# Residual stage of a hybrid decoder step: x turned during the out projection, second 1/rms applied where up rows leave PSUM, squares summed by TensorE

## The chip, the cores and the metric

The kernel runs on one core of a Trainium2 chip. The metric is the device time of one execution in microseconds (us). A core has TensorE (matmuls, PE in the profile; its weight loads are PEld), VectorE (DVE), ScalarE (ACT), GpSimd (POOL) and SyncE (SP), which here issues most transfers from HBM. Engines run their own programs in order and wait for each other by semaphores.

## The reference, cut to what matters

One layer step for 320 token rows (256 of a prompt, 64 of a sample group of 8 x 8), model width 2048, f32. After three mixing branches the layer ends with

```python
def rmsnorm(x, g):
    y = xf * lax.rsqrt(jnp.mean(xf * xf, axis=-1, keepdims=True) + RMS_EPS)
    return y * g

mix = jnp.sum(gates * br, axis=2) @ p['w_out']          # the out projection, 2048 x 2048
h = x + rmsnorm(mix, p['g_post_mix'])
f, conv_new = conv_ffn(rmsnorm(h, p['g_pre_ffn']), conv_prev, ...)
y = h + rmsnorm(f, p['g_post_ffn'])

def conv_ffn(h, conv_prev, w_up, conv_w, conv_b, w_down):
    up = h @ w_up                                        # 2048 x 11264: 5632 gate, 5632 value columns
    ext = jnp.concatenate([conv_prev, up], axis=1)
    conv = conv_b + sum(conv_w[j] * ext[:, j:j + T] for j in range(3))
    gate, val = jnp.split(conv, 2, axis=-1)
    return (jax.nn.gelu(gate) * val) @ w_down, ext[:, -2:]
```

The kernel holds activations transposed: channels on the 128 partitions, the 320 tokens along the free dimension. An rmsnorm needs the sum of squares over channels, so a sum over 16 channel blocks and over partitions.

## The kernel before

**Weights as units.** Every weight matrix is read in units of 1 MB (a tile `raw` of 128 x 2048). ScalarE rounds it to fp32r (`hi`, L209), VectorE subtracts (`lo = raw - hi`, L216), and TensorE multiplies three times, hi x hi, hi x lo and lo x hi (`three`, L225 to L227), because activations are split the same way (`ah`/`al`, `bh`/`bl`). `raw`, `hi` and `lo` have two buffers each. So the `hi` and `lo` of unit u+2 can be made only when TensorE has finished unit u, and they must be there when it finishes unit u+1. A unit of w_out or w_up covers 8 of the 16 channel blocks for two output tiles of 128 channels: 2 x 8 x 3 = 48 matmuls of 320 columns. Two units make a group, which completes two PSUM tiles; tile t lies in bank t mod 4, and banks 4 to 7 serve other work.

**Order of work.** Nothing is scheduled at run time: each engine's program is a list written by hand. In VectorE's program `lo(UF + n)` is the `lo` of unit UF+n+2; in ScalarE's, `his(UF + n, m)` is the `hi` of units UF+n+2 on. UF is the first unit of the channel mixer (FFN).

**Out projection** (`out_pe`, `out_act`, `out_dve`): 16 units in a loop. ScalarE squares each finished tile (L1519) and copies it from PSUM to `mo` (L1551), VectorE adds the squares up (L1524).

**Residual stage** (`res_pe`, `res_act`, `res_dve`). A matmul with a matrix of ones sums the squares over the partitions (L1602); VectorE scales the mean (L1593), ScalarE takes the root (L1580), VectorE the reciprocal (L1595): the first 1/rms. For each of 16 blocks k TensorE turns three pieces of x (`x_transposes`, L424), VectorE scales `mo` by gain and 1/rms (L1645) and adds the turned x out of PSUM (L1648): this is h, in `mix`. ScalarE squares h (L1576), VectorE reduces the squares (L1585, L1588), the ones matmul and the root follow again, then VectorE scales h by gain and second 1/rms (L1658), ScalarE rounds to `ah` (L1634), VectorE subtracts to `al` (L1653). TensorE also turns the convolution state (11 transposes, L1678), and ScalarE copies it out (L1638).

**FFN.** 8 up units (one chunk of gate and value), then `for` 10 turns of 12 units: 4 up units, 4 down units of the chunk before, 4 up units; at the end 4 down units. ScalarE's `rows` copies each finished up tile out of PSUM into `ext` in two pieces of 256 and 64 columns (L1731, L1732). VectorE's `conv` makes from such a tile the causal convolution in six instructions (L1791 to L1803). After the fourth gate tile ScalarE applies the gelu (`gate`, L1741); VectorE multiplies (`value`, L1808), both split the product into `bh`/`bl` (L1746, L1813), and the down units use it. VectorE adds the down tiles up (`down`, L1827). VectorE's list for a turn, before the change:

```python
lo(UF + 8, 1, i); conv(6); lo(UF + 9, 1, i); conv(7); value(i)
lo(UF + 10, 1, i); split(i); conv(8); lo(UF + 11, 1, i)
for g in range(4): down(g); lo(UF + 12 + g, 1, i)
lo(UF + 16, 1, i); conv(9); conv(10)
lo(UF + 17, 1, i); conv(11); lo(UF + 18, 1, i); conv(12)
lo(UF + 19, 1, i); conv(13)
```

(Arguments of `conv` and `down` are cut.) In ScalarE's list `gate()` and then `rows` stand ahead of the `hi` of unit UF+20.

Of the kernel before, what the change touches and what calls it, by code (L numbers as in the profile page):

```python
# [23 lines left out]
P = 128  # L24
# [84 lines left out]
def hybrid_step(nc, A, O):  # L109
    ctx = ExitStack()  # L110
    with ctx:
# [1418 lines left out]

        def out_pe(pe):
            with pe.Fori(0, 4) as i:
                for g in range(2):
                    pe_group(pe, U_OUT + 2 * g, T_OUT + 2 * g, ah, al_, 2, 4, 4, i, None if g else "mx_lo")

        def out_act(act, aa):

            tile_ready(act, U_OUT - 2)
            for c in range(4):

                act.wait_ge(S("gate_free"), 38 + 4 * c)
                aa.do(act.activation(ah[:, 4 * c:4 * c + 4, :], mix[:, 4 * c:4 * c + 4, :], ACT.Copy, scale=0.5), "mx_hi")
            with act.Fori(0, 4) as i:
                for g in range(2):
                    for h in range(2):
                        hi_unit(act, U_OUT + 2 * g + 2 + h, 4, i)
                    for c in range(2):
                        t = T_OUT + 2 * g + c
                        tile_ready(act, U_OUT + 2 * g + 1, 8, i, c + 1)
                        square_act(act, 2 * g + c, bank[t % 4][:, 0:T], 4, i)  # L1550
                        act.activation(mo[:, ds(4 * i + 2 * g + c, 1), :].rearrange("p k t -> p (k t)"),  # L1551
                                       bank[t % 4][:, 0:T], ACT.Copy).then_inc(S(f"tile_out{t % 4}"), 1)

        def out_dve(dve, vv):
# [7 lines left out]
            with dve.Fori(0, 4) as i:  # L1562
                for g in range(2):
                    for h in range(2):
                        lo_unit(dve, U_OUT + 2 + 2 * g + h, 4, i)
                    for c in range(2):
                        add_squares_dve(dve, 2 * g + c, 4, i)


        red_more = gs[:, 0, :]  # L1570

        def rms_squares_act(act, aa, src, sq, ready=None):
            for c in range(4):
                if ready:
                    act.wait_ge(S(ready), 4 * (c + 1))
                aa.do(act.activation(sq[:, 1280 * c:1280 * c + 1280], src[:, 1280 * c:1280 * c + 1280], ACT.Square), "rms_squares")  # L1576
# [4 lines left out]

        def rms_dve(dve, vv, n, sq):
            for c in range(4):
                dve.wait_ge(S("rms_squares"), c + 1)
                vv.do(dve.tensor_reduce(red_more if c else red, sq[:, 1280 * c:1280 * c + 1280].rearrange("p (k t) -> p t k", k=4),  # L1585
                                        AX_X, ALU.add), None)
                if c:
                    vv.do(dve.tensor_tensor(red, red, red_more, ALU.add), "rms_sum" if c == 3 else None)  # L1588
            rms_root_dve(dve, vv, n)
# [20 lines left out]
        def res_pool(pool, pp):  # L1610
# [11 lines left out]
            pool.wait_ge(S("hn_lo"), 4)  # L1622
            pp.do(pool.memset(wk[:, 0:5120], 0.0), "sum_zero")

        def res_act(act, aa):
            for t in range(4):
                act.wait_ge(S(f"tile_out{t}"), T_FFN // 4 + (1 if t < T_FFN % 4 else 0))
            act.wait_ge(S("mx_lo"), 4)
            rms_root_act(act, aa, 0)
            rms_squares_act(act, aa, mixf, wk[:, 0:5120], "h_ready")  # L1630
            rms_root_act(act, aa, 1)
            for c in range(4):
                act.wait_ge(S("hn"), 4 * (c + 1))
                aa.do(act.activation(ah[:, 4 * c:4 * c + 4, :], mo[:, 4 * c:4 * c + 4, :], ACT.Copy), "hn_hi")  # L1634
            for f in range(3):
                act.wait_ge(S("cst_ps"), f + 1)
                w = 512 if f < 2 else 384
                aa.do(act.activation(rwr[:, 5552 + 512 * f:5552 + 512 * f + w], bank[4 + f][:, 0:w], ACT.Copy), "cst_out")  # L1638

        def res_dve(dve, vv):  # L1640
# [3 lines left out]
            for k in range(KD):  # L1644
                vv.do(dve.scalar_tensor_tensor(out=mo[:, k, :], in0=mo[:, k, :], scalar=pcol("g_post_mix", k), in1=rstd,  # L1645
                                               op0=ALU.mult, op1=ALU.mult))
                dve.wait_ge(S("res_ps"), k + 1)
                vv.do(dve.tensor_tensor(mix[:, k, :], mo[:, k, :], bank[4 + k % 4][:, 0:T], ALU.add), "h_ready")  # L1648
            rms_dve(dve, vv, 1, wk[:, 0:5120])

            def lo_parts(c):
                dve.wait_ge(S("hn_hi"), c + 1)
                vv.do(dve.tensor_tensor(al_[:, 4 * c:4 * c + 4, :], mo[:, 4 * c:4 * c + 4, :], ah[:, 4 * c:4 * c + 4, :],  # L1653
                                        ALU.subtract), "hn_lo")

            for c in range(4):
                for k in range(4 * c, 4 * c + 4):
                    vv.do(dve.scalar_tensor_tensor(out=mo[:, k, :], in0=mix[:, k, :], scalar=pcol("g_pre_ffn", k), in1=rstd,  # L1658
                                                   op0=ALU.mult, op1=ALU.mult), "hn")
# [4 lines left out]
        def res_pe(pe):  # L1664
            rms_pe(pe, 0)
            pe.wait_ge(S("x2_in"), 64)
            for k in range(KD):
                if k >= 4:
                    pe.wait_ge(S("h_ready"), k - 3)
                else:  # L1670
                    pe.wait_ge(S("rms_ready_t"), 1)
                x_transposes(pe, x2_tok, k, bank[4 + k % 4]).then_inc(S("res_ps"), 1)
            pe.wait_ge(S("h_ready"), KD)
            rms_pe(pe, 1)
            pe.wait_ge(S("rms_ready_t"), 2)
            for f in range(3):
                for j in range(4 * f, min(4 * f + 4, 11)):
                    last = pe.transpose(bank[4 + f][:, 128 * (j % 4):128 * (j % 4) + 128], cst_raw[:, 128 * j:128 * j + 128], ident[:, :])  # L1678
                last.then_inc(S("cst_ps"), 1)
# [12 lines left out]
        def up_pe(pe, u, t, k=0, i=0, chunks=None):  # L1692
            for g in range(2):
                pe_group(pe, u + 2 * g, t + 2 * g, ah, al_, 2, 12 if k else 0, 24 if k else 0, i, None if g else chunks)
# [16 lines left out]
        def ffn_pe(pe):  # L1711
            up_pe(pe, UF, TF, 0, 0, "hn_lo")
# [9 lines left out]
        def ffn_act(act, aa):  # L1722
            def rows(u, t, q, g, k=0, i=0):

                tk, pk = (24, 32) if k else (0, 0)
                for c in range(2):
                    l, b = 2 * g + c, (t + c) % 4
                    if q >= 4:
                        act.wait_ge(S("ext_free"), lin(q + c - 3, 8 if k else 0, i))
                    tile_ready(act, u, pk, i, c + 1)  # L1730
                    act.activation(ext[:, l, 2:2 + TP], bank[b][:, 0:TP], ACT.Copy)  # L1731
                    act.activation(smp_c(ext)[:, l, :, 2:2 + TB], bank[b][:, TP:T].rearrange("p (b t) -> p b t", b=NB),  # L1732
                                   ACT.Copy).then_inc(S(f"tile_out{b}"), 1)

# [45 lines left out]
        def ffn_dve(dve, vv):  # L1780
            def conv(t, q, k=0, i=0):
# [3 lines left out]
                dve.wait_ge(S(f"tile_out{t % 4}"), lin(t // 4 + 1, 6 if k else 0, i))  # L1785
# [324 lines left out]
```

## Time and profile before

| | |
|---|---|
| device time, median of 3 runs | 2814.52 us (2811.22 to 2815.51) |
| span of the profiled execution, first to last instruction | 2809.2 us |
| TensorE busy | 2484.5 us, 88% |
| VectorE busy | 1546.0 us, 55% |
| ScalarE busy | 859.9 us, 31% |
| GpSimd busy | 98.5 us, 4% |
| mean granted TensorE clock | 0.944 |

The profiled execution has no device time of its own beside its span; the 5.3 us between its span and the median of the runs lie around the first and the last instruction. The span has these parts: memory projections, w_in, mixing and the recurrence up to about 1467 us, the last branch up to 1633 us, the out projection up to 1755 us, the residual stage up to about 1811 us, the FFN up to 2773 us, and the final norm and stores. Busy shares are averages over parts with different limits.

### The profile page before, as it was taken

What the parts mean: (1) busy time and instruction counts of PE and PEld (TensorE: products, weight loads), DVE (VectorE), ACT (ScalarE), POOL (GpSimd) and SP (SyncE); (2) the same over time, 40 slices, a digit from 0 to 9 for tenths busy, and PEclk for the clock granted to TensorE, in tenths of its full rate; (3) what the DMA queues carried; (4) which work ended last, traced back from release to release, by engine and by line L of the source; (5) the groups of instructions that cost most, each with busy time, mean ns of one, the idle gap of its engine ahead of it and who ended that gap; (6) DMA issues with size and microseconds to landing.
All of it is one profiled execution on the core that took longest, in us unless ns stands there. A gap on an engine that the chain in (4) does not pass through costs nothing.

```text
span 2809.2 us, 50485 instructions
## 1 busy us (share of the span) xinstructions
PE 2484.5 (88%) x19707; PEld 2325.8 (83%) x19707; DVE 1546.0 (55%) x2210; ACT 859.9 (31%) x940; POOL 98.5 (4%) x171
## 2 busy tenths in 40 slices
PE   5999999456788998889989989599999999999976
PEld 4799999334677887777879989499999999999975
DVE  4533344513565566656663443766666666666665
ACT  4333333222222122222232333233333333333323
POOL 2000000010000000000000000000000000000001
PEclk9999999669899999999999999699999999999987
DMA  5544444244121223223235444144444444444441
GB/s 184 182 145 149 141 149 149 64 158 149 43 85 58 89 86 119 68 69 101 72 98 164 149 131 150 34 147 145 143 151 148 149 149 149 146 151 145 142 133 49
DMA packets 280233, 346.61 MB, mean 123 GB/s; under 512 B 6735, under 2 KB 240511, under 8 KB 278381
## 3 DMA queue, kind: packets, MB, share of 16 engines
q1 hardware_dynamic: 270365, 308.44, 34.5%
q0 software_dynamic: 9712, 36.30, 4.0%
q8 instruction: 103, 1.69, 0.3%
q14 instruction: 21, 0.17, 0.0%
q10 hardware_dynamic: 32, 0.01, 0.0%
HBM read 333.83 MB, written 10.89 MB: 123 GB/s over the span
## 4 chain that ended last, share of the span: by engine, by line
PE 71%; DVE 14%; issue 6%; ACT 5%; DMA 3%; DVEq 1%; POOL 1%; ACTq 0%; SPq 0%; POOLq 0%
PE bank L225 21%; PE bank L227 20%; PE bank L226 20%; PE bank L1015 5%; ACT hi L209 2%; DVE lo L216 2%; DMA work<-in_cache_mem_k 2%; DVE rw L1799 1%; DVE work L775 1%; PE bank L1384 1%; DVE q L701 1%; PE bank L424 1%; DVE rw L1797 1%; ACT rw L1741 1%; DMA raw<-in_w_in 0%
## 5 line engine op out<-in xcount | busy, mean ns | idle before, releaser
L225 PE MATMUL bank<-ah,hi 128*128 128x320 f32 x3232 | 1027.9, 318 | 45.2 <-DVE lo L216 21.1
L216 DVE TENSOR_TENSOR lo<-raw,hi 128x2048 fp32r<-128x2048 f32 x286 | 655.6, 2292 | 667.6 <-ACT hi L209 653.3
L226 PE MATMUL bank<-al,hi 128*128 128x320 f32 x3232 | 1006.5, 311 | 0.0
L227 PE MATMUL bank<-ah,lo 128*128 128x320 f32 x3232 | 1006.2, 311 | 0.0
L209 ACT ACTIVATE hi<-raw 128x2048 fp32r<-128x2048 f32 x286 | 547.6, 1915 | 1300.2 <-PE bank L227 1267.9
L225 PEld LDWEIGHTS bank<-ah,hi 128*128 128x128 f32 x3232 | 613.8, 190 | 65.9 <-issue 49.8
L226 PEld LDWEIGHTS bank<-al,hi 128*128 128x128 f32 x3232 | 614.5, 190 | 1.4 <-issue 0.2
L227 PEld LDWEIGHTS bank<-ah,lo 128*128 128x128 f32 x3232 | 614.0, 190 | 0.0
L225 PE MATMUL bank<-bh,hi 128*128 128x320 f32 x1088 | 346.9, 319 | 19.3 <-DVE bl L1814 18.5
L226 PE MATMUL bank<-bl,hi 128*128 128x320 f32 x1088 | 337.2, 310 | 0.0
L227 PE MATMUL bank<-bh,lo 128*128 128x320 f32 x1088 | 337.2, 310 | 0.0
L225 PEld LDWEIGHTS bank<-bh,hi 128*128 128x128 f32 x1088 | 205.3, 189 | 24.1 <-DVE bl L1814 18.8
L226 PEld LDWEIGHTS bank<-bl,hi 128*128 128x128 f32 x1088 | 205.5, 189 | 0.6
L227 PEld LDWEIGHTS bank<-bh,lo 128*128 128x128 f32 x1088 | 205.3, 189 | 0.0
L1015 PE MATMUL bank<-work 64*64 64x64 f32 x3616 | 174.9, 231 | 11.8 <-DVE work L775 5.2
L1015 PEld LDWEIGHTS bank<-work 64*64 64x64 f32 x3616 | 136.6, 136 | 49.8 <-issue 49.8
L1827 DVE TENSOR_TENSOR work<-work,bank 128x320 f32<-128x320 f32 x176 | 85.5, 486 | 66.9 <-PE bank L227 55.6
L1799 DVE SCALAR_TENSOR_TENSOR rw<-rw,prm 128x336 f32<-128x336 f32 x176 | 100.2, 569 | 24.0 <-DVE rw L1797 1.6
L784 DVE COPY work<-bank 128x320 f32<-128x320 f32 (+1 forms) x96 | 44.5, 464 | 79.3 <-PE bank L1015 73.4
L1015 PE MATMUL bank<-q,work 64*64 64x64 f32 x384 | 33.6, 249 | 35.1 <-DVE q L784 29.1
L225 PE MATMUL bank<-hi,ah 128*128 128x512 f32 x128 | 51.8, 405 | 10.3 <-DVE lo L216 10.3
L1015 PEld LDWEIGHTS bank<-q,work 64*64 64x64 f32 x384 | 22.3, 144 | 46.1 <-issue 46.1
(335 smaller groups left out, 1791.3 us busy)
## 6 DMA issues: line engine op xcount, KB each, us to landing
raw<-in_w_in SPq DMA_DIRECT2D x98, 1024.0 KB, 5.3
raw<-in_w_up SPq DMA_DIRECT2D x88, 1024.0 KB, 5.1
raw<-in_w_down SPq DMA_DIRECT2D x44, 1024.0 KB, 5.1
raw<-in_w_branch SPq DMA_DIRECT2D x24, 1024.0 KB, 5.5
raw<-in_w_out SPq DMA_DIRECT2D x16, 1024.0 KB, 5.4
raw<-in_w_mem_k SPq DMA_DIRECT2D x8, 1024.0 KB, 5.5
raw<-in_w_mem_v SPq DMA_DIRECT2D x8, 1024.0 KB, 5.1
work<-in_cache_mem_k POOLq DMA_DIRECT2D x8, 1024.0 KB, 5.3
```

The lines of the kernel that those rows point to most:

```text
L209: act.activation(hi[c % NS][:, :], raw[c % 2][:, :], ACT.Copy).then_inc(S("hi_done"), 1)
L216: dve.tensor_tensor(lo[c % NS][:, :], raw[c % 2][:, :], hi[c % NS][:, :], ALU.subtract)\
L225: pe.matmul(out, a_hi, b_hi, start=first, stop=False)
L226: pe.matmul(out, a_hi, b_lo, start=False, stop=False)
L227: return pe.matmul(out, a_lo, b_hi, start=False, stop=last)
L424: last = pe.transpose(out[:, 128 * t:128 * t + m], toks[t][:, 128 * k:128 * k + 128], ident[0:m, 0:m])
L701: vv.do(dve.reciprocal(sq, sq))
L775: vv.do(dve.tensor_tensor(o, a, b, op), sem)
L784: vv.do(dve.tensor_copy(o[:, 0:n], pbank(name)[:, 0:n]), "ring_out")
L1015: last = pe.matmul(out[r, :], a[r, :], b[r, :], start=start and n == 0, stop=stop and n == len(pairs) - 1, **kw)
L1799: vv.do(dve.scalar_tensor_tensor(out=o, in0=x, scalar=w, in1=o, op0=ALU.mult, op1=ALU.add), "gate_conv" if j == 2 and q % 8 == 3 else None)
L1827: dve.tensor_tensor(f, f, bank[b][:, 0:T], ALU.add).then_inc(S(f"tile_out{b}"), 1)
```

## The change

- x and the convolution state are turned in the out projection: after its eight groups TensorE makes 3, 3, 3, 3, 2, 2, 0, 0 blocks of x transposes, and the 11 of the state after the seventh. ScalarE copies them from PSUM (x into `mix`), and it applies the gain g_post_mix as it copies the projection's tiles. The loops over the 16 units are written out.
- In the residual stage VectorE works in four chunks of four blocks: `mo` x 1/rms, `mix` + `mo`, each on 128 x 1280. ScalarE makes `ah` as h x gain without the second 1/rms, VectorE `al` by one instruction per block.
- ScalarE squares h by chunks, and TensorE sums them: 16 matmuls of the ones matrix with f32 squares, in four groups of four among the matmuls of the first two up units (`first_up_pe`). The reduce, its additions and the separate scaling of h go.
- The second 1/rms is applied where up rows leave PSUM: `rows` moves from ScalarE's to VectorE's list, as two products with `rstd` (256 and 64 columns), and `conv` no longer waits for ScalarE's copy.

```diff
+        X_AFTER = [3, 3, 3, 3, 2, 2, 0, 0]
         def out_pe(pe):
+            for n in range(8):
+                pe_group(pe, U_OUT + 2 * n, T_OUT + 2 * n, ah, al_, 2, 0, 0, 0, None if n else "mx_lo")
+                if n == 0:
+                    pe.wait_ge(S("x2_in"), 64)
+                for k in range(k, k + X_AFTER[n]):
+                    if k >= 4:
+                        pe.wait_ge(S("xt_out"), k - 3)
+                    x_transposes(pe, x2_tok, k, bank[4 + k % 4]).then_inc(S("res_ps"), 1)
...
+                if n == 6:
+                    pe.wait_ge(S("xt_out"), KD)
+                    for f in range(3):
+                        for j in range(4 * f, min(4 * f + 4, 11)):
+                            last = pe.transpose(...)
+                        last.then_inc(S("cst_ps"), 1)
         def out_act(act, aa):
...
+            for n in range(8):
+                for h in range(2):
+                    hi_unit(act, u + 2 + h)
+                for f in range(3) if n == 7 else ():
...
+                    act.activation(rwr[:, 5552 + 512 * f:5552 + 512 * f + w], bank[4 + f][:, 0:w], ACT.Copy)...
+                for c in range(2):
+                    square_act(act, 2 * n + c, bank[b][:, 0:T])
+                    act.activation(mo[:, 2 * n + c, :], bank[b][:, 0:T], ACT.Copy, scale=pcol("g_post_mix", 2 * n + c))...
+                for k in range(k, k + X_AFTER[n]):
+                    act.wait_ge(S("res_ps"), k + 1)
+                    act.activation(mix[:, k, :], bank[4 + k % 4][:, 0:T], ACT.Copy).then_inc(S("xt_out"), 1)
...
         def res_act(act, aa):
             rms_root_act(act, aa, 0)
-            rms_squares_act(act, aa, mixf, wk[:, 0:5120], "h_ready")
-            rms_root_act(act, aa, 1)
             for c in range(4):
-                aa.do(act.activation(ah[:, 4 * c:4 * c + 4, :], mo[:, 4 * c:4 * c + 4, :], ACT.Copy), "hn_hi")
+                act.wait_ge(S("h_ready"), c + 1)
+                for k in range(4 * c, 4 * c + 4):
+                    act.activation(ah[:, k, :], mix[:, k, :], ACT.Copy, scale=pcol("g_pre_ffn", k)).then_inc(S("hn_hi"), 1)
+                act.activation(h_sq[:, 4 * c:4 * c + 4, :], mix[:, 4 * c:4 * c + 4, :], ACT.Square).then_inc(S("rms_squares"), 1)
         def res_dve(dve, vv):
             rms_root_dve(dve, vv, 0)
-            for k in range(KD):
-                vv.do(dve.scalar_tensor_tensor(out=mo[:, k, :], in0=mo[:, k, :], scalar=pcol("g_post_mix", k), in1=rstd, ...))
-                vv.do(dve.tensor_tensor(mix[:, k, :], mo[:, k, :], bank[4 + k % 4][:, 0:T], ALU.add), "h_ready")
-            rms_dve(dve, vv, 1, wk[:, 0:5120])
+            dve.wait_ge(S("xt_out"), KD)
             def lo_parts(c):
+                for k in range(4 * c, 4 * c + 4):
+                    dve.scalar_tensor_tensor(out=al_[:, k, :], in0=mix[:, k, :], scalar=pcol("g_pre_ffn", k), in1=ah[:, k, :],
+                                             op0=ALU.mult, op1=ALU.subtract).then_inc(S("hn_lo"), 1)
             for c in range(4):
-                for k in range(4 * c, 4 * c + 4):
-                    vv.do(dve.scalar_tensor_tensor(out=mo[:, k, :], in0=mix[:, k, :], scalar=pcol("g_pre_ffn", k), in1=rstd, ...), "hn")
+                vv.do(dve.tensor_tensor(mo[:, m, :], mo[:, m, :], bmid(rstd, 4), ALU.mult))
+                vv.do(dve.tensor_tensor(mix[:, m, :], mix[:, m, :], mo[:, m, :], ALU.add), "h_ready")
                 if c:
                     lo_parts(c - 1)
             lo_parts(3)
+        def first_up_pe(pe):
+            for h in range(2):
+                for c in range(2):
+                    for k in range(8):
+                        if c == 0 and k % 4 == 0:
+                            pe.wait_ge(S("hn_lo"), kk + 4)
+                        last = three(pe, bank[(TF + c) % 4][:, 0:T], ..., ah[:, kk, :], al_[:, kk, :], kk == 0, kk == KD - 1)
+                        if c == 0 and k % 4 == 3:
+                            pe.wait_ge(S("rms_squares"), kk // 4 + 1)
+                            for m in range(kk - 3, kk + 1):
+                                sq = pe.matmul(bank[4][:, 0:T], ones[:, :], h_sq[:, m, :], start=m == 0, stop=m == KD - 1)
...
         def ffn_act(act, aa):
-                    act.activation(ext[:, l, 2:2 + TP], bank[b][:, 0:TP], ACT.Copy)
-                    act.activation(smp_c(ext)[:, l, :, 2:2 + TB], bank[b][:, TP:T].rearrange(...), ACT.Copy).then_inc(...)
...
+            his(UF, 1)
+            rms_root_act(act, aa, 1)
+            his(UF + 1, 3)
+            gate()
+            his(UF + 4, 4)
             with aa.loop(0, NCH - 1, {"gate_act": 1, "ff_hi": 2}) as i:
+                his(UF + 8, 3, 1, i)
                 split(i)
+                his(UF + 11, 7, 1, i)
                 gate()
-                rows(UF + 17, TF + 28, 12, 0, 1, i)
                 his(UF + 18, 2, 1, i)
-                rows(UF + 19, TF + 30, 14, 1, 1, i)
         def ffn_dve(dve, vv):
+            def rows(u, t, q, k=0, i=0):
+                for c in range(2):
+                    tile_ready(dve, u, 32 if k else 0, i, c + 1)
+                    vv.do(dve.tensor_tensor(ext[:, l, 2:2 + TP], bank[b][:, 0:TP], rstd[:, 0:TP], ALU.mult))
+                    dve.tensor_tensor(smp_c(ext)[:, l, :, 2:2 + TB], bank[b][:, TP:T]..., rstd[:, TP:T]..., ALU.mult).then_inc(...)
+                    dve.wait_ge(S(f"tile_out{b}"), lin((t + c) // 4 + 1, 6 if k else 0, i))
...
                 lo(UF + 8, 1, i)
-                conv(TF + 6, 6, 1, i)
+                conv(6, 1, i)
+                conv(7, 1, i)
+                rows(UF + 9, TF + 8, 8, 1, i)
                 lo(UF + 9, 1, i)
-                conv(TF + 7, 7, 1, i)
                 value(i)
...
                 lo(UF + 16, 1, i)
-                conv(TF + 9, 9, 1, i)
-                conv(TF + 10, 10, 1, i)
+                conv(9, 1, i)
+                conv(10, 1, i)
+                rows(UF + 17, TF + 28, 12, 1, i)
                 lo(UF + 17, 1, i)
-                conv(TF + 11, 11, 1, i)
+                conv(11, 1, i)
                 lo(UF + 18, 1, i)
-                conv(TF + 28, 12, 1, i)
+                conv(12, 1, i)
+                rows(UF + 19, TF + 30, 14, 1, i)
                 lo(UF + 19, 1, i)
-                conv(TF + 29, 13, 1, i)
+                conv(13, 1, i)
```

## Rows read from the trace of the kernel before

**Rows 1.** Windows: from:to, length, busy (count) of each engine, PEclk, DMA share, GB/s.

```profile
1811.00:1815.00 4.00, 3.75 (x26) 3.65 (x26) 3.82 (x6) 1.40 (x2) 0.00 (x0) 0.97 0.02 4
80.00:130.00 50.00, 49.41 (x223) 38.30 (x224) 23.10 (x21) 16.84 (x12) 2.16 (x4) 1.00 0.56 187
```

**Rows 2.** Timeline of ScalarE around the residual stage: start, duration, instruction [idle before].

```profile
1754.76 1.91 ACT L209 ACTIVATE hi<-raw 128x2048 fp32r<-128x2048 f32 x1 [5.12 <-PE bank L227]
...
1824.03 1.92 ACT L209 ACTIVATE hi<-raw 128x2048 fp32r<-128x2048 f32 x1 [5.11 <-PE bank L227]
```

**Rows 3.** Timeline of VectorE: the first 1/rms.

```profile
1764.06 2.15 DVE L1595 RECIPROCAL small<-small 128x320 f32<-128x320 f32 x1 [1.96 <-ACT small L1580]
```

**Rows 4.** Groups by line and shape, VectorE: count, busy us, mean ns, idle before.

```profile
L1658 DVE SCALAR_TENSOR_TENSOR work<-mix,prm,small 128x320 f32<-128x320 f32 x16 | 8.8, 552 | 0.6
L1653 DVE TENSOR_TENSOR al<-work,ah 128x1280 fp32r<-128x1280 f32 x4 | 6.0, 1492 | 0.1
```

**Rows 5.** Timeline of TensorE, x turned among the memory projections' matmuls.

```profile
87.31 0.38 PE L424 MATMUL bank<-ident,work 128*128 128x128 f32 x2
...
88.40 0.50 PE L225 MATMUL bank<-hi,ah 128*128 128x512 f32 x1
88.73 0.40 PE L226 MATMUL bank<-lo,ah 128*128 128x512 f32 x1
```

**Rows 6.** Timeline of TensorE at the lower clock: the ones matmul, first up matmuls.

```profile
1760.06 1.44 PE L1602 MATMUL bank<-small,ones 128*128 128x320 f32 x2 [5.34 <-DVE small L1524]
...
1808.50 0.47 PE L225 MATMUL bank<-ah,hi 128*128 128x320 f32 x1
1808.77 0.47 PE L226 MATMUL bank<-al,hi 128*128 128x320 f32 x1
```

**Rows 7.** Timeline of ScalarE, second up half of the first turn.

```profile
1929.98 1.92 ACT L209 ACTIVATE hi<-raw 128x2048 fp32r<-128x2048 f32 x1 [5.12 <-PE bank L227]
...
1944.83 1.33 ACT L1741 ACTIVATE rw<-rw 128x1352 f32<-128x1352 f32 x1 [5.90 <-DVE rw L1799]
1946.35 0.39 ACT L1731 ACTIVATE rw<-bank 128x256 f32<-128x256 f32 x1 [0.18 <-ACT rw L1741]
...
1947.10 1.94 ACT L209 ACTIVATE hi<-raw 128x2048 fp32r<-128x2048 f32 x1
1951.10 1.92 ACT L209 ACTIVATE hi<-raw 128x2048 fp32r<-128x2048 f32 x1 [2.06 <-PE bank L227]
...
1958.93 1.92 ACT L209 ACTIVATE hi<-raw 128x2048 fp32r<-128x2048 f32 x1 [5.14 <-PE bank L227]
```

**Rows 8.** Timeline of VectorE, the same stretch.

```profile
1932.01 2.29 DVE L216 TENSOR_TENSOR lo<-raw,hi 128x2048 fp32r<-128x2048 f32 x1 [4.83 <-ACT hi L209]
...
1940.34 2.29 DVE L216 TENSOR_TENSOR lo<-raw,hi 128x2048 fp32r<-128x2048 f32 x1 [0.21 <-DVE rw L1803]
...
1949.16 2.29 DVE L216 TENSOR_TENSOR lo<-raw,hi 128x2048 fp32r<-128x2048 f32 x1 [3.73 <-ACT hi L209]
...
1954.46 2.29 DVE L216 TENSOR_TENSOR lo<-raw,hi 128x2048 fp32r<-128x2048 f32 x1 [0.21 <-DVE rw L1803]
```

**Rows 9.** Groups by line and shape, VectorE: products with one source in PSUM.

```profile
L775 DVE TENSOR_TENSOR work<-work,bank 128x256 f32<-128x256 f32 x24 | 10.1, 421 | 14.8 <-PE bank L1015 13.9
...
L775 DVE TENSOR_TENSOR q<-bank,q 128x64 f32<-128x64 f32 x24 | 5.4, 224 | 21.0 <-PE bank L1015 21.0
```

**Rows 10.** Timeline of VectorE in the first turn: gaps between instructions with waits.

```profile
1891.99 1.22 DVE L1813 TENSOR_TENSOR bl<-rw,bh 128x1024 fp32r<-128x1024 f32 x1
1893.24 0.42 DVE L1814 TENSOR_TENSOR bl<-rw,bh 128x256 fp32r<-128x256 f32 x1
...
1899.11 1.70 DVE L1827 TENSOR_TENSOR work<-work,bank 128x320 f32<-128x320 f32 x3
1901.82 0.49 DVE L1827 TENSOR_TENSOR work<-work,bank 128x320 f32<-128x320 f32 x1 [1.00 <-PE bank L227]
```

**Rows 11.** Waits of TensorE: who waited for whom, us in total, times, longest.

```profile
PE bank L225 <- DVE lo L216: 32.0, 21, 10.3
```

More of the change, by code:

```diff
@@ L1529, in start_squares_dve @@
                 dve.wait_ge(S("squares_added"), before + n + 1)
+        X_AFTER = [3, 3, 3, 3, 2, 2, 0, 0]
         def out_pe(pe):
-            with pe.Fori(0, 4) as i:
-                for g in range(2):
-                    pe_group(pe, U_OUT + 2 * g, T_OUT + 2 * g, ah, al_, 2, 4, 4, i, None if g else "mx_lo")
+            k = 0
+            for n in range(8):
[6 more added lines that the diff above has]
+                    x_transposes(pe, x2_tok, k, bank[4 + k % 4]).then_inc(S("res_ps"), 1)
+                k = k + 1 if X_AFTER[n] else k
+                if n == 6:
+                    pe.wait_ge(S("xt_out"), KD)
+                    for f in range(3):
+                        for j in range(4 * f, min(4 * f + 4, 11)):
+                            last = pe.transpose(bank[4 + f][:, 128 * (j % 4):128 * (j % 4) + 128],
+                                                cst_raw[:, 128 * j:128 * j + 128], ident[:, :])
+                        last.then_inc(S("cst_ps"), 1)
         def out_act(act, aa):
@@ L1542, in out_act @@
                 aa.do(act.activation(ah[:, 4 * c:4 * c + 4, :], mix[:, 4 * c:4 * c + 4, :], ACT.Copy, scale=0.5), "mx_hi")
[L1543 to L1552, printed above, removed]
+            k = 0
+            for n in range(8):
+                u, t = U_OUT + 2 * n, T_OUT + 2 * n
+                for h in range(2):
+                    hi_unit(act, u + 2 + h)
+                for f in range(3) if n == 7 else ():
+                    act.wait_ge(S("cst_ps"), f + 1)
+                    w = 512 if f < 2 else 384
+                    act.activation(rwr[:, 5552 + 512 * f:5552 + 512 * f + w], bank[4 + f][:, 0:w], ACT.Copy).then_inc(S("cst_out"), 1)
+                for c in range(2):
+                    b = (t + c) % 4
+                    tile_ready(act, u + 1, part=c + 1)
+                    square_act(act, 2 * n + c, bank[b][:, 0:T])
+                    act.activation(mo[:, 2 * n + c, :], bank[b][:, 0:T], ACT.Copy, scale=pcol("g_post_mix", 2 * n + c))\
+                       .then_inc(S(f"tile_out{b}"), 1)
+                if n == 0:
+                    act.wait_ge(S("mx_lo"), 4)
+                for k in range(k, k + X_AFTER[n]):
+                    act.wait_ge(S("res_ps"), k + 1)
+                    act.activation(mix[:, k, :], bank[4 + k % 4][:, 0:T], ACT.Copy).then_inc(S("xt_out"), 1)
+                k = k + 1 if X_AFTER[n] else k
         def out_dve(dve, vv):
@@ L1561, in out_dve @@
             start_squares_dve(dve, 0)
[L1562 to L1576, printed above, removed]
+            for n in range(8):
+                for h in range(2):
+                    lo_unit(dve, U_OUT + 2 + 2 * n + h)
+                for c in range(2):
+                    add_squares_dve(dve, 2 * n + c)
         def rms_root_act(act, aa, n):
@@ L1580, in rms_root_act @@
             aa.do(act.activation(rstd, rstd, ACT.Sqrt), "rms_root")
[L1582 to L1589, printed above, removed]
         def rms_root_dve(dve, vv, n):
@@ L1664, in res_pe @@
         def res_pe(pe):
+            pe.wait_ge(S("cst_out"), 3)
             rms_pe(pe, 0)
[L1666 to L1679, printed above, removed]
+        def first_up_pe(pe):
+            pe.wait_ge(S("rms_mean"), 1)
+            for h in range(2):
+                pe.wait_ge(S("lo_done"), UF + h + 1)
+                s = (UF + h) % NS
+                for c in range(2):
+                    if h == 0:
+                        bank_free(pe, TF + c)
+                    for k in range(8):
+                        kk, o = 8 * h + k, 256 * k + 128 * c
+                        if c == 0 and k % 4 == 0:
+                            pe.wait_ge(S("hn_lo"), kk + 4)
+                        last = three(pe, bank[(TF + c) % 4][:, 0:T], hi[s][:, o:o + P], lo[s][:, o:o + P],
+                                     ah[:, kk, :], al_[:, kk, :], kk == 0, kk == KD - 1)
+                        if c == 0 and k % 4 == 3:
+                            pe.wait_ge(S("rms_squares"), kk // 4 + 1)
+                            for m in range(kk - 3, kk + 1):
+                                sq = pe.matmul(bank[4][:, 0:T], ones[:, :], h_sq[:, m, :], start=m == 0, stop=m == KD - 1)
+                            if m == KD - 1:
+                                sq.then_inc(S("rms_ps"), 1)
+                    last.then_inc(S("parts"), 1)
         ext = rwr[:, 0:1352].rearrange("p (k t) -> p k t", k=4)
@@ L1690, in smp_c, with up_pe @@
             return t[:, :, TP + 2:CEXT].rearrange("p k (b t) -> p k b t", b=NB)
-        def up_pe(pe, u, t, k=0, i=0, chunks=None):
-            for g in range(2):
-                pe_group(pe, u + 2 * g, t + 2 * g, ah, al_, 2, 12 if k else 0, 24 if k else 0, i, None if g else chunks)
+        def up_pe(pe, u, t, k=0, i=0, first=0):
+            for g in range(first, 2):
+                pe_group(pe, u + 2 * g, t + 2 * g, ah, al_, 2, 12 if k else 0, 24 if k else 0, i)
         def down_pe(pe, u, t, k=0, i=0, c=0):
@@ L1711, in ffn_pe @@
         def ffn_pe(pe):
-            up_pe(pe, UF, TF, 0, 0, "hn_lo")
+            first_up_pe(pe)
+            up_pe(pe, UF, TF, first=1)
             up_pe(pe, UF + 4, TF + 4)
@@ L1722, in ffn_act @@
         def ffn_act(act, aa):
[L1723 to L1730, printed above, removed]
-                    act.activation(ext[:, l, 2:2 + TP], bank[b][:, 0:TP], ACT.Copy)
-                    act.activation(smp_c(ext)[:, l, :, 2:2 + TB], bank[b][:, TP:T].rearrange("p (b t) -> p b t", b=NB),
-                                   ACT.Copy).then_inc(S(f"tile_out{b}"), 1)
             def his(u, n, k=0, i=0):
@@ L1828, in down @@
                     dve.wait_ge(S(f"tile_out{b}"), lin(tt // 4 + 1, 6 if k else 0, i))
+            dve.wait_ge(S("ext_set"), 1)
             for u in range(8):
+                if u % 2:
+                    rows(UF + u, TF + u - 1, u - 1)
                 lo(UF + u)
+                if u == 0:
+                    rms_root_dve(dve, vv, 1)
                 if u == 1:
@@ L1835, in ffn_dve @@
                 if u in (1, 3, 5):
-                    conv(TF + u - 1, u - 1)
-                    conv(TF + u, u)
+                    conv(u - 1)
+                    conv(u)
             dve.wait_ge(S("sum_zero"), 1)
@@ L1846, in ffn_dve @@
                 split(i)
-                conv(TF + 8, 8, 1, i)
+                conv(8, 1, i)
+                rows(UF + 11, TF + 10, 10, 1, i)
                 lo(UF + 11, 1, i)
```

50 lines of the change are left out of this document (12 added, 38 removed).

## The prediction

> **What bounds the kernel now.** I read the page first (busy shares, the chain that ended last), then the windows and the timelines of the stretches that the change touches, then the waits. TensorE is the engine that the others serve, in all parts that matter here. In the out projection and the FFN it is dense: 7.04 us for a unit, since three units lie between the starts 1929.98 and 1951.10 [rows 7], so 147 ns for a matmul of 320 columns. What is lost there is short: units wait for VectorE's `lo` for 32.0 us in 21 waits over the whole program [rows 11]. The residual stage is different: the last out unit ends at 1754.76 and the second up unit at 1824.03 (the next `hi` starts the moment a unit ends) [rows 2], 69.27 us of which two units' work is 14.1. There VectorE's chain sets the end.
>
> **Added to the out projection.** TensorE has no free time in it, so what it turns there adds in full. The same helper ran earlier among dense matmuls: six transposes (two blocks) took 88.40 - 87.31 = 1.09 us, and the first matmul behind them cost 0.33 us instead of about 0.23 [rows 5]; the granted clock there was 1.00, the full 2.4 GHz [rows 1]. So 16 blocks x 0.545 = 8.7, seven restarts x 0.1 = 0.7, 11 transposes of the state x 0.18 = 2.0: **+11.4 us**. Between 9.4 (state at no cost) and 13 (each restart 0.33). ScalarE's added copies lie in its idle time (3 to 5 us before each `hi`). The three copies of the state stand behind the last `hi` and ahead of the last squares, but VectorE's additions wait there for the end of a `lo` anyway; I cost them at nothing, at most 0.5. The loops written out: nothing, since the first eight up units are written out already.
>
> **The residual stage after.** First 1/rms as now: from 1754.76 to 1766.21, the reciprocal's end [rows 3]: 11.5. VectorE then makes two chunks of h, four instructions of 128x1280, 1.49 + 0.03 each [rows 4]: 6.1; four instructions of `al` at 0.55 [rows 4]: 2.2. Then TensorE starts, and from here it is the slower: per chunk VectorE needs 3.0 + 2.2 us; TensorE has 96 matmuls and 16 sums of squares. It starts at the lower clock, 1.2 GHz, where a matmul comes every 0.27 us [rows 6]; before the change it made the first chunk's 12 so, and from about 1811 had the full clock (0.97 in the window behind) [rows 1]. I take the same: 12 x 0.27 = 3.2, 84 x 0.147 = 12.3. A sum of squares is two f32 matmuls; the two took 1.44 us at the lower clock [rows 6], 1.24 without the 0.20 by which a matmul's row outlasts its spacing (0.47, 0.27). No row has it at the full clock; scaled by 147 to 267 it is 0.6 to 0.68, with the switches between kinds: one at 1.1, 15 at 0.62, 10.4. Sum 11.5 + 6.1 + 2.2 + 3.2 + 12.3 + 10.4 = 45.7 against 69.3: **-23.6 us**. If all squares cost 1.24, -14.2; if each costs 0.53, -25.5. The second 1/rms (about 3.3 us) lies under the second unit's last 24 matmuls; its first user, `rows` of that unit, stands ahead of a `lo` that waits 2.04 for ScalarE anyway. GpSimd's memsets move with their waits and nobody waits for them. Residual stage and out projection together: **-12.2**, between -3 and -16.
>
> **The FFN.** ScalarE loses 88 pairs of copies and VectorE gets 88 pairs of products. Same shapes, one source in PSUM: 0.421 and 0.224 [rows 9]. Between the two stands a wait on itself, 0.03 (1.25 from start to start for 1.22) [rows 10]; behind them waits on computed counts, 0.12 (three additions in 1.70, so 0.605 from start to start for 0.49) [rows 10]. One `rows` is two tiles: 2 x 0.795 + 0.07 at its ends = R = **1.66 us**. Below: 1.29, with no gaps; above: 1.85, with 0.14 at each.
>
> Where does it stand? Call E16 the end of unit UF+16, 1929.98 [rows 7]. Without waiting E18, E19, E20 are 14.08, 21.12, 28.16 later.
>
> *Ahead of lo(UF+17).* It starts 10.36 after E16 now (1940.34), behind one `lo` and two `conv` [rows 8], ends at 12.65 and is needed at 14.08. With R ahead of it, it starts at 12.02 and ends at 14.31. A unit that waited ended 7.48 after its `lo` (1958.93 against 1949.16 + 2.29) [rows 7, 8], so E19 = 21.79: 0.67 lost.
>
> *The gelu.* From the start of lo(UF+17) to that of the gelu are 4.49, to ScalarE's next work 1.52 more (1946.35, which now is the `hi`, no longer `rows`) [rows 7], to the `lo` 2.06, its length 2.29, the unit 7.48: 17.84. E20 = 12.02 + 17.84 = 29.86, 1.03 more lost. Now E20 is 28.95, 0.79 lost [rows 7]: ScalarE gives back 0.75 that VectorE takes twice over.
>
> *Ahead of lo(UF+9) of the next turn.* lo(UF+18) starts at 20.09. One `lo` and one `conv` are 5.30 from start to start, with two `conv` 8.33 [rows 8]. So lo(UF+19) starts 5.30 + R later, the next lo(UF+8) 5.30, lo(UF+9) 8.33 + R: at 42.34, its unit ends 9.77 later at 52.11, against E20 + 21.12 = 50.98: 1.13 lost. In these eight up units VectorE never catches up; in the four down units it does.
>
> Sum: 10 x 0.67 + 9 x (1.03 - 0.79) + 9 x 1.13 + 0.67 for the first turn, which has no backlog = 19.7; nine, because the tenth gelu lies before the gap at the end and the first turn has no turn before it. At the end the last lo(UF+19) starts 5.26 instead of 3.36 after its unit [rows 7, 8], and the gap before the last down units grows by 1.9. **+21.6 us.** In general 10(R - 0.99) + 9(2R - 2.19) + R - 0.99 + 2.2 + R + 0.2: at R = 1.29 it is 10, at 1.85 it is 27.
>
> The Trainium skill (VectorE: DVE Perf Modes, The TRN2 errata) gives a VectorE instruction that reads PSUM 120 cycles plus one per column at 0.96 GHz. By that the products take 0.39 and 0.19, R would be 1.54 and the loss some 18 us; the shapes' own rows are higher, and I keep to them.
>
> **Total.** -12.2 + 21.6 = +9.4. The profiled execution spans 2809.2 and with the 5.3 around it stands at the median, 2814.5: **2824 us**.
>
> **Rivals.**
> 1. *VectorE's new work is hidden* in its 45% of idle time and only the residual gain counts. For it: ScalarE used to do it at no cost, and `rows` waits for TensorE as the `lo` behind it does. Against it: [rows 8] show lo(UF+17) starting 0.21 behind `conv`, with no idle time. It decides if R is below about 1.0. Then 2814.5 - 12.2 = 2802. Chance 0.15.
> 2. *The two cancel*: R near 1.3 to 1.4, because the sequencer works out its counts while VectorE is busy. Loss 10 to 13, 2813 to 2815. Chance 0.25.
> 3. *TensorE's sums of squares stay dear*: all at the lower clock's price, or the clock comes back late because VectorE feeds it in pieces. The residual gain falls to 3 and the time is 2814.5 - 3 + 21.6 = 2833. Chance 0.1.
>
> **How the numbers follow.** The forecast (R 1.5 to 1.85, gain 8 to 14) has 0.5: 2819 to 2830 for itself. About 0.2%, 5.6 us, is what this measurement can tell from no change. Slower: the forecast and rival 3, 0.6. The same: rival 2, 0.25. Faster: rival 1, 0.15. The range leaves out rival 1 and the far half of rival 3: 2808 to 2833.
>
> **What would show it.** The out projection ends 11 us later; the first up unit starts about 20 us behind the last out unit instead of some 53 [rows 2, 6]. In each turn three waits of TensorE for `lo` L216, of about 0.7, 1.0 and 1.1 us, where there was one of 0.8; turns 87.3 us long instead of 85.3. A turn that stays at 85.3 refutes the FFN part; a residual stage over 50 us refutes the other. Wrong also if turned blocks cost TensorE nothing.

## The result and the profile after

The changed kernel takes 2825.19 us (median of 15 runs, 2818.38 to 2829.41) against 2814.52 us before (median of 15, 2809.38 to 2821.97): ratio 1.0034, 95% interval 1.0026 to 1.0043, slower by 10.7 us in the medians. The forecast was 2824. The profiled execution spans 2823.2 us and took 2825.46. In every run whose span and time are both known, the time is 1.7 to 3.0 us above the span; so the 2809.2 us of the trace before belong to an execution of about 2811 to 2812, somewhat faster than the median, and not to one with 5.3 us around its span.

The best reading is by stage, from the starts of ScalarE's `hi` (TensorE's end of a unit releases it). Timeline of ScalarE after the change, answering to [rows 2]: the last branch unit, the last out unit, the first and the second up unit and the last up unit ended, then the program's last `hi`.

```profile
1638.18 1.91 ACT L209 ACTIVATE hi<-raw 128x2048 fp32r<-128x2048 f32 x1 [4.48 <-PE bank L227]
...
1771.47 1.91 ACT L209 ACTIVATE hi<-raw 128x2048 fp32r<-128x2048 f32 x1 [5.12 <-PE bank L227]
...
1805.23 1.92 ACT L209 ACTIVATE hi<-raw 128x2048 fp32r<-128x2048 f32 x1 [3.23 <-PE bank L227]
...
1816.59 1.91 ACT L209 ACTIVATE hi<-raw 128x2048 fp32r<-128x2048 f32 x1 [2.60 <-PE bank L227]
...
2732.03 1.91 ACT L209 ACTIVATE hi<-raw 128x2048 fp32r<-128x2048 f32 x1 [1.76 <-PE bank L227]
...
2768.08 1.92 ACT L209 ACTIVATE hi<-raw 128x2048 fp32r<-128x2048 f32 x1 [5.11 <-PE bank L227]
```

The same points in the trace before, beside the two of [rows 2]:

```profile
1631.74 1.91 ACT L209 ACTIVATE hi<-raw 128x2048 fp32r<-128x2048 f32 x1 [4.47 <-PE bank L227]
...
2718.46 1.91 ACT L209 ACTIVATE hi<-raw 128x2048 fp32r<-128x2048 f32 x1 [2.06 <-PE bank L227]
...
2754.12 1.92 ACT L209 ACTIVATE hi<-raw 128x2048 fp32r<-128x2048 f32 x1 [5.11 <-PE bank L227]
```

| stage, us | before | after | change | forecast |
|---|---|---|---|---|
| end of the last branch unit to that of the last out unit | 123.02 | 133.29 | +10.3 | +11.4 |
| to the second up unit's end | 69.27 | 45.12 | -24.15 | -23.6 |
| to the last up unit's end | 894.43 | 915.44 | +21.0 | +19.7 |
| to the start of the program's last `hi` | 35.66 | 36.05 | +0.4 | +1.9 |
| sum | | | +7.5 | +9.4 |

The two profiled spans differ by 14.0; the 6.4 that are left arose ahead of the out projection, where nothing was changed. In the nine kernels traced here that point lies between 1630 and 1643 us, with no order in it that would follow the changes; why it scatters is not shown. So stages are compared inside one trace and kernels by their runs. The changed stages account for 7.5 of the 10.7 us between the medians; the other 3.2 are not located.

**The residual stage.** Timeline of TensorE after: the first 1/rms, the first up matmuls, sums of squares, answering to [rows 6]. An x8 stands for four sums, since a sum in f32 is two matmuls.

```profile
1776.85 1.40 PE L1608 MATMUL bank<-small,ones 128*128 128x320 f32 x2 [5.48 <-DVE small L1524]
1791.19 0.60 PE L225 MATMUL bank<-ah,hi 128*128 128x320 f32 x1 [12.94 <-DVE al L1652]
...
1794.26 0.47 PE L227 MATMUL bank<-ah,lo 128*128 128x320 f32 x1
1794.53 3.18 PE L1685 MATMUL bank<-work,ones 128*128 128x320 f32 x8
1797.30 0.55 PE L225 MATMUL bank<-ah,hi 128*128 128x320 f32 x1
...
1799.30 2.32 PE L1685 MATMUL bank<-work,ones 128*128 128x320 f32 x8
1801.21 0.55 PE L225 MATMUL bank<-ah,hi 128*128 128x320 f32 x1
```

The first up matmul starts 19.72 us after the last out unit's end, where the prediction had 19.8. From then on TensorE waits for nobody until the second unit ends: the first four sums of squares take 2.77 us (1794.53 to 1797.30), part of them at the lower clock, and four at the full one 1.91 (1799.30 to 1801.21). Windows of the same stretch (all engines, then granted clock, DMA share, GB/s), answering to [rows 1]:

```profile
1790.00:1797.00 7.00, 5.81 (x18) 5.02 (x19) 6.93 (x10) 5.18 (x9) 0.00 (x0) 0.55 0.00 0
1797.00:1815.00 18.00, 18.00 (x103) 15.93 (x102) 9.42 (x13) 5.57 (x8) 1.92 (x1) 1.00 0.18 59
```

**The FFN.** Timelines of ScalarE and of VectorE in the second up half of the first turn, answering to [rows 7] and [rows 8].

```profile
1923.18 1.91 ACT L209 ACTIVATE hi<-raw 128x2048 fp32r<-128x2048 f32 x1 [5.13 <-PE bank L227]
1930.22 1.92 ACT L209 ACTIVATE hi<-raw 128x2048 fp32r<-128x2048 f32 x1 [5.13 <-PE bank L227]
1939.65 1.33 ACT L1739 ACTIVATE rw<-rw 128x1352 f32<-128x1352 f32 x1 [7.51 <-DVE rw L1796]
1941.17 1.91 ACT L209 ACTIVATE hi<-raw 128x2048 fp32r<-128x2048 f32 x1 [0.18 <-ACT rw L1739]
1944.85 1.91 ACT L209 ACTIVATE hi<-raw 128x2048 fp32r<-128x2048 f32 x1 [1.77 <-PE bank L227]
1952.96 1.92 ACT L209 ACTIVATE hi<-raw 128x2048 fp32r<-128x2048 f32 x1 [6.20 <-PE bank L227]
```

```profile
1925.22 2.29 DVE L216 TENSOR_TENSOR lo<-raw,hi 128x2048 fp32r<-128x2048 f32 x1 [4.83 <-ACT hi L209]
...
1933.47 0.43 DVE L1774 TENSOR_TENSOR rw<-bank,small 128x256 f32<-128x256 f32 x1
1933.93 0.23 DVE L1775 TENSOR_TENSOR rw<-bank,small 128x64 f32<-128x64 f32 x1
1934.28 0.42 DVE L1774 TENSOR_TENSOR rw<-bank,small 128x256 f32<-128x256 f32 x1
1934.74 0.23 DVE L1775 TENSOR_TENSOR rw<-bank,small 128x64 f32<-128x64 f32 x1
1935.16 2.29 DVE L216 TENSOR_TENSOR lo<-raw,hi 128x2048 fp32r<-128x2048 f32 x1 [0.19 <-DVE rw L1775]
...
1943.20 2.29 DVE L216 TENSOR_TENSOR lo<-raw,hi 128x2048 fp32r<-128x2048 f32 x1 [2.95 <-ACT hi L209]
...
1950.10 2.29 DVE L216 TENSOR_TENSOR lo<-raw,hi 128x2048 fp32r<-128x2048 f32 x1 [0.19 <-DVE rw L1775]
...
1955.84 2.29 DVE L216 TENSOR_TENSOR lo<-raw,hi 128x2048 fp32r<-128x2048 f32 x1 [0.65 <-DVE rw L1800]
```

`rows` (L1774, L1775) now stands between `conv` and `lo`. In the prediction's terms: lo(UF+17) starts 11.98 us after E16 (1923.18), where it was 10.36 before, so R, the time of one `rows`, is 1.62. E19 is 21.67 (21.12 without waiting), E20 29.78. These are two losses, 0.55 and 1.07. The third, ahead of the next turn's lo(UF+9), shows in ScalarE's view a little later: two units that should be 7.04 apart are 8.44 apart, 1.40 lost. A turn takes 87.5 us, where it took 85.3.

```profile
1967.04 1.91 ACT L209 ACTIVATE hi<-raw 128x2048 fp32r<-128x2048 f32 x1 [5.12 <-PE bank L227]
...
1975.48 1.92 ACT L209 ACTIVATE hi<-raw 128x2048 fp32r<-128x2048 f32 x1 [4.37 <-PE bank L227]
```

And the waits of TensorE count them, answering to [rows 11]: 42 where there were 21. From the first up unit on they are 30 instead of 9, three in a turn for about one.

```profile
PE bank L225 <- DVE lo L216: 48.2, 42, 10.3
...
PE bank L225 <- DVE bl L1811: 20.2, 1, 20.2
```

### The profile page after: what moved, and what is told of

Read it like the earlier page. It is cut to its first block, busy times and chain, and to the rows that moved or that the text cites. A ratio compares the mean times of both kernels' runs of the same rounds, so it can differ in the third digit from the quotient of the medians.

```text
span 2823.2 us, 50389 instructions
## 1 busy us (share of the span) xinstructions
PE 2494.3 (88%) x19737; PEld 2330.4 (83%) x19737; DVE 1581.1 (56%) x2351; ACT 835.0 (30%) x792; POOL 98.4 (3%) x171
## 4 chain that ended last, share of the span: by engine, by line
PE 63%; DVE 18%; issue 8%; ACT 5%; DMA 3%; DVEq 1%; POOL 1%; ACTq 0%; SPq 0%; POOLq 0%
PE bank L225 19%; PE bank L227 17%; PE bank L226 17%; PE bank L1015 5%; DVE rw L1796 3%; ACT hi L209 3%; DVE lo L216 2%; DVE rw L1794 1%; DVE work L775 1%; DMA work<-in_cache_mem_k 1%; DVE rw L1774 1%; PE bank L1384 1%; DVE q L701 1%; PE bank L424 1%; DMA work<-in_cache_mem_v 1%
## 5 line engine op out<-in xcount | busy, mean ns | idle before, releaser
L225 PE MATMUL bank<-bh,hi 128*128 128x320 f32 x1088 | 346.2, 318 | 21.0 <-DVE bl L1811 20.2
L225 PE MATMUL bank<-hi,ah 128*128 128x512 f32 x128 | 51.6, 403 | 10.3 <-DVE lo L216 10.3
```

What stands on the lines that cost most here:

```text
L225: pe.matmul(out, a_hi, b_hi, start=first, stop=False)
```

## The experiments

Times are medians of the kernel's own runs, ratios are to the kernel before, run beside it on the same chip. There it took 2813.23 us beside kernels 1 to 4 (9 runs) and, on another chip, 2813.75 beside kernels 5 to 7 (21 runs). The change itself was not run again on these chips, so its 2825.19 comes from other runs; the kernel before moved by 1.3 us between them.

**1. Residual stage alone.** The changed kernel with the FFN lists of the kernel before; the second 1/rms is computed but not multiplied in, so its result is not the layer's.

```diff
         def ffn_act(act, aa):
+            def rows(u, t, q, g, k=0, i=0): ...      # ScalarE copies, as before
         def ffn_dve(dve, vv):
-            def rows(u, t, q, k=0, i=0): ...
```

> The change's out projection and residual stage, with the FFN lists of the kernel before (ScalarE copies the up rows). Left out: the product with the second 1/rms. Theory (VectorE's rows ahead of lo cost about 21 us in the FFN, the rest of the change gives back 12 to 14): 2814.5 - 13 = about 2801, with turns of 85.3 us as before. Rival 1 (the FFN lists cost nothing, the whole change's loss comes from the transposes in the out projection or from work ahead of it): about 2825. Rival 3 (sums of squares dear): 2811.

Measured: 2800.74 us, ratio 0.9954 (0.9941 to 0.9968). Its trace has the out projection at 133.7 us, the stage behind it at 45.4 and the up and down units at 895.6. The part that was meant to gain gains 12.5 us; the prediction had 12.2.

**2. FFN lists alone.** The kernel before with VectorE's and ScalarE's FFN lists of the change. It multiplies 1/rms in twice.

```diff
 # in the kernel before
-                lo(UF + 16, 1, i); conv(9); conv(10); lo(UF + 17, 1, i)
+                lo(UF + 16, 1, i); conv(9); conv(10); rows(UF + 17, ...); lo(UF + 17, 1, i)
```

> The kernel before with only the FFN lists of the change: VectorE's rows with two products (a second factor 1/rms too many is applied). Theory: turns of 87.1 to 87.3 us against 85.3, and 2814.5 + 21 = about 2836. Rival 1 (hidden): 2815. If the two parts of the change add up, this and the residual part alone together move the time by what the whole change does, +10.

Measured: 2839.82 us, ratio 1.0095 (1.0073 to 1.0117). Its up and down units take 916.5 us against 894.4, so 22 of the 26.6 us lie where the theory has them; the rest is not located and lies within the noise (the interval is 12 us wide). Added up, kernels 1 and 2 give +14.1 us in the medians and +9.7 by stages; the whole change has +10.7 and +7.5. Waits of TensorE in its trace:

```profile
PE bank L225 <- DVE lo L216: 48.6, 42, 10.3
```

**3. The same work in another order.**

```diff
                 lo(UF + 8, 1, i)
                 conv(6, 1, i)
-                conv(7, 1, i)
                 rows(UF + 9, TF + 8, 8, 1, i)
                 lo(UF + 9, 1, i)
+                conv(7, 1, i)
                 value(i)
...
                 conv(10, 1, i)
-                rows(UF + 17, TF + 28, 12, 1, i)
                 lo(UF + 17, 1, i)
                 conv(11, 1, i)
+                rows(UF + 17, TF + 28, 12, 1, i)
                 lo(UF + 18, 1, i)
                 conv(12, 1, i)
-                rows(UF + 19, TF + 30, 14, 1, i)
                 lo(UF + 19, 1, i)
                 conv(13, 1, i)
+                rows(UF + 19, TF + 30, 14, 1, i)
```

> The whole change with VectorE's list in another order: each rows stands where VectorE waits for ScalarE's hi anyway (behind conv 6, behind conv 11, behind conv 13), conv 7 behind lo(UF+9) again. Same instructions, same counts. Theory (it is the order, not the amount of work): no wait ahead of lo(UF+17) and lo(UF+9), the gelu's wait shrinks from 1.0 to 0 to 0.2 because ScalarE has no rows before the hi; turns of 84.5 to 84.8 us, 2825 - 26 = about 2797. Rival (VectorE's products cost TensorE in another way: more work, reads of PSUM beside its writes): turns stay near 87 and the time near 2825.

Measured: 2799.88 us, ratio 0.9950 (0.9936 to 0.9963): 25 us less than the change, with the same instructions; turns are 84.9 us. Waits of TensorE, VectorE's timeline at the same place and ScalarE's at E19 and E20:

```profile
PE bank L225 <- DVE lo L216: 27.8, 13, 10.1
```

```profile
1930.01 2.29 DVE L216 TENSOR_TENSOR lo<-raw,hi 128x2048 fp32r<-128x2048 f32 x1 [0.21 <-DVE rw L1800]
...
1935.23 0.42 DVE L1774 TENSOR_TENSOR rw<-bank,small 128x256 f32<-128x256 f32 x1
...
1936.40 0.23 DVE L1775 TENSOR_TENSOR rw<-bank,small 128x64 f32<-128x64 f32 x1
1938.06 2.29 DVE L216 TENSOR_TENSOR lo<-raw,hi 128x2048 fp32r<-128x2048 f32 x1 [1.43 <-ACT hi L209]
```

```profile
1940.76 1.92 ACT L209 ACTIVATE hi<-raw 128x2048 fp32r<-128x2048 f32 x1 [2.83 <-PE bank L227]
1947.81 1.92 ACT L209 ACTIVATE hi<-raw 128x2048 fp32r<-128x2048 f32 x1 [5.14 <-PE bank L227]
```

`rows` now lies where VectorE would have waited for ScalarE, with 1.43 us of waiting left behind it. The up and down units take 890.8 us, 3.6 less than before the change: E20 now comes 7.05 us after E19, where it came 7.83 after it before, because the gelu no longer has `rows` behind it on ScalarE. The reads of PSUM are the same as in the change and the loss is gone, which rules out the rival that VectorE's reads of PSUM disturb TensorE.

**4. R made longer.**

```diff
                     vv.do(dve.tensor_tensor(ext[:, l, 2:2 + TP], bank[b][:, 0:TP], rstd[:, 0:TP], ALU.mult))
+                    vv.do(dve.tensor_tensor(smp_c(ext)[:, l, :, 2:2 + TB], bank[b][:, TP:T]..., rstd[:, TP:T]..., ALU.mult))
                     dve.tensor_tensor(smp_c(ext)[:, l, :, 2:2 + TB], bank[b][:, TP:T]..., rstd[:, TP:T]..., ALU.mult).then_inc(...)
```

> The whole change with the 64-column product of each tile made twice, so R grows by 2 x 0.25 = 0.5 us. Theory (formula of the prediction, 30 us for each us of R): +15, about 2840, and 1.5 us more in each turn. Rival (VectorE has slack in the FFN and only a fixed cost was paid): +0 to +3, about 2826.

Measured: 2838.59 us, ratio 1.0089 (1.0073 to 1.0104), 13.4 more than the change in the medians. ScalarE's timeline at E16 and VectorE's at lo(UF+17):

```profile
1916.25 1.92 ACT L209 ACTIVATE hi<-raw 128x2048 fp32r<-128x2048 f32 x1 [5.12 <-PE bank L227]
```

```profile
1928.74 2.29 DVE L216 TENSOR_TENSOR lo<-raw,hi 128x2048 fp32r<-128x2048 f32 x1 [0.19 <-DVE rw L1777]
```

12.49 - 10.36 gives R = 2.13, 0.51 more. The up and down units take 933.4 us, 17.9 more, against 15 by the formula. Of these, 14.8 are the list's: most turns take 89.0 us for 87.5, three times 0.51, so work ahead of the `lo` costs its own length at every place and no slack is left. The other 3.1 are the clock's, which the formula does not have. Ahead of lo(UF+9) TensorE now waits some 1.85 us in each turn from the second on; behind two of these nine waits the granted clock fell (0.50 from 1964 to 1966), and the unit ended 10.7 us after the one before it, not 9.15. Behind the other seven it stayed at 1.00.

**5. One-pass sums of squares.**

```diff
-                act.activation(h_sq[:, 4 * c:4 * c + 4, :], mix[...], ACT.Square).then_inc(S("rms_squares"), 1)
+                act.activation((bh if c < 2 else bl)[:, 4 * (c % 2):4 * (c % 2) + 4, :], mix[...], ACT.Square).then_inc(...)
-                                sq = pe.matmul(bank[4][:, 0:T], ones[:, :], h_sq[:, m, :], ...)
+                                sq = pe.matmul(bank[4][:, 0:T], ones_r[:, :], (bh if m < 8 else bl)[:, m % 8, :], ...)
```

> The whole change with the squares of h written as fp32r and summed against an fp32r matrix of ones, so each of the 16 sums is one matmul instead of two. It measures the term of the prediction that no row had (16 sums for 10.4 us). Theory (TensorE sets the pace of the first two up units): a sum falls from about 0.5 us to 0.15, from the last out unit's end to the second up unit's end 45.1 falls to about 40 us, and the time from 2825 to 2820. Rival (VectorE's chain of h and al sets it): no change, 2825.

Measured: 2818.26 us, ratio to before 1.0021 (1.0012 to 1.0031). The stage behind the out projection falls from 45.1 to 39.1 us. TensorE's timeline at the full clock, four sums (the tile of fp32r ones bears the name `head_ones`) and the next up matmul:

```profile
1796.61 0.75 PE L1687 MATMUL bank<-bh,head_ones 128*128 128x320 f32 x4
1797.19 0.31 PE L225 MATMUL bank<-ah,hi 128*128 128x320 f32 x1
```

0.58 us for four, 0.145 each, against 0.48 each as two f32 matmuls. The stage shrank by 6.0 us, so TensorE does set the pace there.

**6. Half of x turned later.**

```diff
-        X_AFTER = [3, 3, 3, 3, 2, 2, 0, 0]
+        X_AFTER = [3, 3, 2, 0, 0, 0, 0, 0]
         def res_pe(pe):
             rms_pe(pe, 0)
+            pe.wait_ge(S("rms_mean"), 1)
+            for k in range(8, KD):
...
+                x_transposes(pe, x2_tok, k, bank[4 + k % 4]).then_inc(S("res_ps"), 1)
...                                                   # then the 11 transposes of the state
```

> The whole change with only the first 8 blocks of x turned in the out projection; the other 8 and the convolution state are turned behind the first ones matmul, where TensorE waits 12.9 us for VectorE. Theory (turned blocks cost TensorE about 0.55 us each in the out projection and 0.18 for each piece of the state, and nothing in the gap): the out projection 6 to 6.5 us shorter, the stage behind it 45 to 46 us as now: 2825 - 6 = 2819. Rival (the work in the gap makes ScalarE's copies late, so the first al and the first up matmul): the gap grows by 2 to 6 us and nothing is won, 2821 to 2825.

Measured: 2820.01 us (2811.01 to 2826.93), ratio 1.0014 (1.0001 to 1.0027). The out projection takes 127.9 us instead of 133.3, 5.4 less where 6 to 6.5 were expected; the stage behind it takes 45.0, as in the change. TensorE's timeline of the gap:

```profile
1778.09 7.39 PE L424 MATMUL bank<-ident,rw 128*128 128x128 f32 x24 [0.66 <-DVE small L1591]
1786.00 2.61 PE L1670 MATMUL bank<-ident,q 128*128 128x128 f32 x11 [0.53 <-ACT mix L1628]
1790.37 0.61 PE L225 MATMUL bank<-ah,hi 128*128 128x320 f32 x1 [1.76 <-DVE al L1647]
```

At the lower clock the eight blocks and the state keep TensorE busy for 10 us, but the gap holds them; the first up matmul still comes 19.72 us after the last out unit (1790.37 - 1770.65).

**7. All three.**

> The order of e3, the one-pass sums of e5 and the later turning of e6 together. If the three add up: 2800 - 5 - 6 = 2789. If the later turning and the faster sums meet the same limit, VectorE's chain between the first 1/rms and the last al, one of the two is lost: 2794.

Measured: 2786.97 us, ratio 0.9903 (0.9886 to 0.9919): 27 us less than before and 38 less than the change. Its stages are 127.9, 39.0 and 891.0 us. The three kernels alone had 25, 7 and 5 us less than the change, 37 together: the savings add up.

## Why the prediction was right

**Turning x in the out projection** was costed at +11.4 and took +10.3. After each of the first four groups the next unit came 8.80 us later instead of 7.04, so nine transposes cost 1.76 (0.545 x 3 + 0.1 = 1.74 forecast). The state's 11 were mis-sized: priced at 0.18 each, 2.0 us, they cost 1.2 in a row.

**VectorE's chain to the first up matmul**: 19.8 forecast, 19.72 measured, each of its three parts within about 0.1 us.

**The first two up units** came out at 25.4 us for 25.9. The first 12 matmuls took 3.3 us for 3.2. The 16 sums took 2.77 + 3 x 1.91 = 8.5 us, and the up matmul behind each four another 0.24 more than its fellows: 9.5 for 10.4, which was to hold such switches. The rest took 12.6 for 12.3. Inside the sums two errors partly cancel. At the full clock they were cheaper, 0.54 us each with the switch for 0.62. The lower clock lasted longer than assumed, into the first four sums and not only for the 12 matmuls: 0.55 in the window 1790 to 1797 is full speed for 0.7 of its 7 us, so the rise came about 5 us behind the first matmul. So the -23.6 is right (-24.15), and its last term was sized less well than the total looks.

**The FFN** is where the sign came from, and it went by the forecast's mechanism. R was 1.62 for 1.66, the products 0.425 and 0.225 on average, as the rows of the same shapes had them. An estimate from the cycles that the Trainium skill (VectorE: DVE Perf Modes, The TRN2 errata) gives for a read of PSUM has them at 0.39 and 0.19, below what the trace shows. The losses in a turn are 0.55, 1.07 and 1.40 for 0.67, 1.03 and 1.13. The third is larger because a step was missing: between the last `conv` of a turn and lo(UF+8) of the next the loop closes, and VectorE idled 0.65 there (1955.84), not the 0.21 it idles between `conv` and `lo` inside the turn. Before the change that lay under a wait for ScalarE, which lasted 1.43.

**The end** gave the longer idle time, 20.2 us for 18.5 before, but only 0.4 us of time. After the gap TensorE ran at the lower clock again in both kernels, and the first unit behind it took 8.9 us (2752.20 to 2761.07) where it had taken 10.2 (2736.94 to 2747.10): the rise to the full clock came sooner, about 3 us behind the first matmul and not 6. The prediction's sum has no term for that; its +1.9 was too large.

**The rivals.** Hidden work (2802) is ruled out by kernels 1 and 2: the FFN lists cost 22 to 27 us. Cheap `rows` is ruled out by R. Dear squares, the third, by 8.5 us for all 16, though the later rise of the clock that it names did happen. That the total came within 1.2 us of the forecast is partly luck: by stages the sum was 7.5 for 9.4, and the 3.2 us that are not located made up for it. What the forecast did not see is how near the other sign was: the idle time that rival 1 counted on is there, and kernel 3 uses it.

## What to carry to other kernels

Going by these kernels, work moved to an engine that is half idle is free only if its place in that engine's list falls into a wait. Write down for each place what starts next, when it is needed, and by how much it is early; R minus that slack, summed over the places and turns, is the price (here 30 us for each us of R). Moving the same instructions to where the engine waits turned 21 us of loss into 3.6 of gain. And if a chain leaves TensorE idle for 13 us, work that is not needed early belongs into that gap, even at half the clock, and not among dense matmuls: that gave back 5 us here.

## What the runs showed of the hardware that was not expected

- After an idle stretch the lower clock, 1.2 GHz, lasted for different times with the same dense matmuls behind it. At the gap before the last down units it was about 6 us before the change (granted 0.50 from 2742 to 2743, 0.97 in the next us) and about 3 us after it (0.80 from 2755 to 2756). At the first up unit it was 3.6 before and about 5 after, there with sums of squares among the matmuls.
- A short wait can be followed by the lower clock: in kernel 4 nine waits ahead of lo(UF+9) lasted 1.82 to 1.87 us each; the granted clock fell to 0.50 behind two of them, which cost 1.5 us each time, and stayed at 1.00 behind the others.
- Turning x did not bring the full clock back: before the change TensorE turned 48 pieces from 1766.36 on for 15.15 us, and the granted clock was 0.50 from 1766 to 1781.
- A sum over partitions of a 128x320 tile cost TensorE 0.48 us in f32 (two matmuls of 0.24), or 0.54 with the longer matmul behind each four, and 0.145 us with fp32r operands.
- Where the loop closes, VectorE idled 0.65 us between two instructions that lie 0.21 apart elsewhere in the change (0.19 in kernel 3, where another instruction stands last).
